# A hybrid RG-LRU and sliding-window attention layer: attention tiles regrouped around keys shifted by 64

**Profile.** One profiled execution on the slowest core, in us unless ns is written; L12 is line 12 of the kernel. 1 busy time (PEld: TensorE's weight loads), 2 busy tenths in 40 slices (PEclk: granted clock), 3 DMA queues, 4 the chain that ended last, 5 costly groups with the idle time before them and its releaser, 6 DMA issues.

```text
span 2405.2 us, 32769 instructions; the slowest of 8 cores (2394.8 to 2405.2 us)
## 1 busy us (share of the span) xinstructions
PE 2305.9 (96%) x11356; PEld 1073.8 (45%) x11560; DVE 1314.1 (55%) x1719; ACT 838.0 (35%) x1352; POOL 169.5 (7%) x317
## 2 busy tenths in 40 slices
PE   4899999999999999999999999989999999999998
PEld 3534444555544444444445444334444444444443
DVE  7545667688845365111684566568886451111167
ACT  4345566766620123110001656676664011100100
POOL 1000000000000000111000000000000000100100
PEclk9999999999999999999999999999999999999999
DMA  8334433344379977665875333334444886654573
GB/s 222 64 70 79 74 67 54 61 77 78 68 159 230 222 169 149 115 113 110 240 209 106 71 71 68 62 52 77 80 79 95 220 219 114 106 96 79 83 224 123
DMA packets 93520, 279.73 MB, mean 116 GB/s; under 512 B 29336, under 2 KB 40344, under 8 KB 80928
## 3 DMA queue, kind: packets, MB, share of 16 engines
q0 software_dynamic: 44928, 160.45, 39.6%
q1 hardware_dynamic: 48144, 116.65, 14.6%
q10 hardware_dynamic: 288, 0.52, 0.1%
HBM read 388.71 MB, written 37.75 MB: 177 GB/s over the span
## 4 chain that ended last, share of the span: by engine, by line
PE 86%; DVE 6%; issue 3%; DMA 2%; ACT 2%; SPq 1%; DVEq 0%; ACTq 0%; POOL 0%; POOLq 0%
PE ps L703 50%; PE ps L720 17%; PE ps L749 9%; PE ps L833 2%; PE ps L787 2%; DMA s_all<-x 2%; PE ps L814 1%; DVE s_all L1178 1%; PE ps L819 1%; PE ps L817 1%; SPq L1406 1%; PE ps L795 1%; PE ps L730 1%; DVE s_all L1208 1%; DVE s_all L1012 0%
## 5 line engine op out<-in xcount | busy, mean ns | idle before, releaser
L703 PE MATMUL ps<-s_all 128*128 128x512 bf16 (+2 forms) x6422 | 1387.0, 371 | 16.5 <-DVE s_all L1087 6.2
L703 PEld LDWEIGHTS ps<-s_all 128*128 128x128 bf16 x6560 | 634.4, 98 | 735.9 <-issue 53.3
L720 PE MATMUL ps<-s_all 128*128 128x512 bf16 x2004 | 448.1, 381 | 4.9 <-DVE s_all L1224 2.3
L1232 DVE SCALAR_TENSOR_TENSOR s_all<-s_all,ps 128x512 f32<-128x512 f32 x128 | 87.5, 686 | 539.9 <-PE ps L720 539.1
L981 ACT ACTIVATE s_all<-ps,s_all 128x512 f32<-128x512 f32 x128 | 87.8, 687 | 715.6 <-PE ps L703 709.5
L720 PEld LDWEIGHTS ps<-s_all 128*128 128x128 bf16 x2048 | 200.6, 98 | 245.2 <-issue 7.8
L893 ACT ACTIVATE s_all<-ps 128x512 bf16<-128x512 f32 x248 | 133.9, 592 | 286.4 <-PE ps L787 286.4
L749 PE MATMUL ps<-s_all 128*128 128x512 bf16 x1004 | 220.3, 379 | 4.9 <-DVE s_all L1240 3.8
L1328 POOL DMA_DIRECT2D s_all<-w_in x196 | 104.2, 532 | 1501.7 <-PE ps L703 1450.2
L749 PEld LDWEIGHTS ps<-s_all 128*128 128x128 bf16 x1024 | 100.0, 98 | 125.1 <-issue 4.7
L1116 DVE TENSOR_TENSOR s_all<-s_all 128x1024 bf16<-128x1024 bf16 x124 | 85.3, 688 | 101.5 <-ACT s_all L893 100.8
(11 more groups left out here) (101 smaller groups left out, 1786.3 us busy)
## 6 DMA issues: line engine op xcount, KB each, us to landing
s_all<-w_in POOLq DMA_DIRECT2D x196, 512.0 KB, 5.7
s_all<-x SPq DMA_DIRECT2D x32, 1024.0 KB, 9.0
s_all<-w_attn_out POOLq DMA_DIRECT2D x32, 512.0 KB, 6.1
s_all<-w_rnn_out POOLq DMA_DIRECT2D x32, 512.0 KB, 6.3
r_s<-s_all SPq DMA_DIRECT2D x16, 1024.0 KB, 5.4
s_all<-w_o POOLq DMA_DIRECT2D x32, 512.0 KB, 9.7
s_all<-r_s SPq DMA_DIRECT2D x16, 1024.0 KB, 6.5
out<-s_all SPq DMA_DIRECT2D x15, 1024.0 KB, 4.4
```

The costliest lines, as they stand in the source:

```text
L703: mm = e.matmul(bank[:, 0:n], lhsT=wt[:, kc, :], rhs=HT[ps][:, kc, cs:cs + n], start=kc == 0, stop=kc == 15)
L720: mm = e.matmul(bank, lhsT=wt[:, kc, :], rhs=src[:, kc, 512 * h:512 * h + 512], start=kc == 0, stop=kc == 15)
L1232: e.scalar_tensor_tensor(out=d, in0=d, scalar=1.0, in1=BK[plan.bank[key]], op0=ALU.add, op1=ALU.mult).then_inc(dve_y.sem, dve_y.step(key))
```

**Old kernel.**

| | before |
|---|---|
| three timed runs, us | 2547.01 (median), 2405.7, 2573.18 |
| the profiled execution, us | 2406.97 |
| its span on the slowest core, us | 2405.2 (cores: 2394.8 to 2405.2) |
| TensorE busy, us (share of the span) | 2305.9 (96%) |
| VectorE busy | 1314.1 (55%) |
| ScalarE busy | 838.0 (35%) |
| chain that ended last | TensorE 86%, VectorE 6%, issue 3%, DMA 2%, ScalarE 2% |
| granted TensorE clock, mean per core | 0.990 to 0.995 |

**Task.**

```python
def hybrid_layer(h, ...):                        # h: (8, 16 + 2048, 2048)
    z = h @ w_in + b_in                          # 12800 columns
    xr, gr, q, k, v, ga, mg = jnp.split(z, ...)
    hr = rg_lru(causal_depthwise_conv(xr, conv_w, conv_b), ...)
    y_a = (hr * jax.nn.silu(gr)) @ w_rnn_out
    q = rope(q.reshape(B, T, 32, 64), pos)
    k = rope(k.reshape(B, T, 4, 64), pos)
    o = sliding_window_sink_attention(q, k, v.reshape(B, T, 4, 64), sinks)
    y_b = (o * jax.nn.silu(ga)) @ w_attn_out
    mixed = g[..., :2048] * y_a + g[..., 2048:] * y_b        # g = sigmoid(mg)
    return layer_norm(ALPHA * h + mixed @ w_o + b_o, ...)

def sliding_window_sink_attention(q, k, v, sinks):
    # per block of 128 queries: 16 meta keys, the block before, the block itself
    band_ok = (jb <= qi) & (qi - jb < 128)
    s = where(mask, q @ kk.T / 8, NEG_INF)
    m = maximum(s.max(-1), sink)
    p = exp(s - m)
    return (p / (p.sum(-1) + exp(sink - m))) @ vv
```

**Change tried.** The key and value tiles get 64 columns or rows in front, so that a block's main tile holds the 128 keys from 64 before its first query. The rest of the band (64 older keys for the first 64 queries, the last 64 keys for the last 64), the meta keys and the sink share one more tile, KX, MKX and VX, which VectorE and ScalarE fill before the attention of each pass. Scores, sums and values then take a matmul of 512 columns and two of 256 per half, one exponential covers two banks, and the sink is an exponential written into the mask. The values are made in nine blocks instead of eight. The dense steps in the attention stage turn around two banks instead of three, a block's matmuls lie in one item (`early`) and its VectorE work in the other (`later`), and the first key head's items start three dense steps later.

```diff
-        def even(kh, n):
+        def early(kh, n):
             if n < 8:
-                scores(kh, n, 0)
-                meta_scores(kh, n)
-
-        def odd(kh, n):
-            if n < 8 and (ps, n) != (0, 0):
-                scores(kh, n, 1)
+                self.add("scores", (ps, kh, n))
             if n > 0:
                 self.add("weighted", (ps, kh, n - 1))
-                late.append(("heads", (ps, kh, n - 1)))
-
-        def attention(kh, groups):
+
+        def later(kh, n):
+            if n < 8:
+                self.add("mask", (ps, kh, n))
+            if n > 0:
+                self.add("heads", (ps, kh, n - 1))
+
+        def attention(kh, groups, lead=0.0):
             for n in range(9):
-                items.append(lambda n=n: even(kh, n))
-                items.append(lambda n=n: odd(kh, n))
-            pace[:] = [0.0, 18.0 / groups]
+                items.append(lambda n=n: early(kh, n))
+                items.append(lambda n=n: later(kh, n))
+            pace[1] = 18.0 / (groups - lead)
+            pace[0] = -lead * pace[1]
...
-            for b in range(8):
+            for b in range(9):
                 v_block(b)
-
+            self.add("carry", 1)
+            self.add("values", 1)
+
+        self.zpool = [0, 1]
         for kh in range(3):
-            attention(kh, (16.0, 16.0, 14.0)[kh])
+            attention(kh, (16.0, 16.0, 14.0)[kh], (3.0, 0.0, 0.0)[kh])
...
+    KX = sb([4, 8, 192], BF16, AT0)
+    MKX = sb([4, 8, 128], BF16, AT0 + 12288)
+    VX = [sb([8, 4, 64], BF16, AT0 + 20480 + 4096 * i) for i in range(2)]
...
+    SM, SX = psum[:, 1024:2048], psum[:, 2048:3072]
...
+                    for half in range(2):
+                        r0 = 64 * half
+                        take(2 + half)
+                        e.matmul(BK[2 + half].rearrange("p (a b) -> p a b", a=4), lhsT=KT[r0:r0 + 64, kh, q0 + 64:q0 + 192], rhs=q[r0:r0 + 64, :, q0:q0 + 128],
+                                 start=True, stop=True).then_inc(pe_s.sem, pe_s.step(key + ("m",)))
+                        freed[2 + half] = [(act_p, key + (0,))]
+                    for j in range(2):
+                        for half in range(2):
+                            r0 = 64 * half
+                            take(4 + half)
+                            mm = e.matmul(BK[4 + half].rearrange("p (a b) -> p a b", a=4)[:, :, 64 * j:64 * j + 64],
+                                          lhsT=KX[r0:r0 + 64, kh, n, 64 * (1 - j):64 * (1 - j) + 128],
+                                          rhs=q[r0:r0 + 64, :, q0 + 64 * j:q0 + 64 * j + 64], start=True, stop=True)
+                    mm.then_inc(pe_s.sem, pe_s.step(key + ("x",)))
...
                     for b, den in ((7, 1), (6, 0)):
                         take(b)
                         for half in range(2):
-                            e.matmul(BK[b][64 * half:64 * half + 64, :], lhsT=ones[:] if den else vc, rhs=ptc[:, half, :], start=True, stop=False)
-                        if not alone:
+                            e.matmul(BK[b][64 * half:64 * half + 64, :], lhsT=(sum_m0 if alone else sum_m) if den else Vt[:, n + 1, kh, :], rhs=pm[:, half, :],
+                                     start=True, stop=False)
+                        for j in range(2):
                             for half in range(2):
-                                e.matmul(BK[b][64 * half:64 * half + 64, :], lhsT=ones[:] if den else vp, rhs=ptp[:, half, :], start=False, stop=False)
-                        for half in range(2):
-                            mm = e.matmul(BK[b][64 * half:64 * half + 64, :], lhsT=ON[0:72, 2 * kh + half, :] if den else VM[0:72, kh, half, :],
-                                          rhs=pm[0:72, :], start=False, stop=True)
+                                mm = e.matmul(BK[b][64 * half:64 * half + 64, :].rearrange("p (a b) -> p a b", a=4)[:, :, 64 * j:64 * j + 64],
+                                              lhsT=(sum_x1 if j else sum_x00 if alone else sum_x0) if den else VX[j][:, n, kh, :],
+                                              rhs=px[:, half, :, 64 * j:64 * j + 64], start=False, stop=j == 1)
...
+                    for which in range(2):
+                        w.wait_ge(pe_s, key + ("mx"[which],))
+                        e.activation(out=PT[n % 2][which].rearrange("p a b -> p (a b)"), in_=(SM, SX)[which], func=AF.Exp, scale=0.125).then_inc(
+                            act_p.sem, act_p.step(key + (which,)))
...
+                    if ps == 1:
+                        for tb in range(5, 8):
+                            w.wait_ge(y_out[tb % 3], (0, tb))
+                        w.wait_ge(dve_o, (0, 7, 0))
+                        for c in range(2):
+                            w.wait_ge(move_of((1, "k", c)), (1, "k", c))
+                    w.wait_ge(dve_carry, ("last keys", "first keys")[1 - ps])
+                    e.tensor_copy(out=KX[:, :, :, 64:128], in_=KM[:].unsqueeze(2).broadcast_to([128, 4, 8, 64]))
+                    e.tensor_copy(out=KX[:, :, :, 0:64], in_=KT[:, :, 128:128 + NT].rearrange("p a (b c) -> p a b c", b=8)[:, :, :, 64:128])
+                    e.tensor_copy(out=KX[:, :, :, 128:192], in_=KT[:, :, 0:NT].rearrange("p a (b c) -> p a b c", b=8)[:, :, :, 0:64]).then_inc(
+                        dve_carry.sem, dve_carry.step(("keys", ps)))
+                    w.wait_ge(c_in["cstb"], 0)
+                    e.tensor_copy(out=MKX[:].rearrange("p a b c -> p (a b) c"), in_=mask_x.unsqueeze(1).broadcast_to([128, 32, 128])).then_inc(
+                        dve_carry.sem, dve_carry.step(("masks", ps)))
+                elif kind == "values":
+                    w.wait_ge(dve_v, (key, "v", 8))
+                    w.wait_ge(dve_carry, ("masks", key))
+                    vm = VM[:].unsqueeze(1)
+                    e.tensor_copy(out=VX[0][0:64], in_=vm[0:64].broadcast_to([64, 8, 4, 64]))
+                    e.tensor_copy(out=VX[1][64:128], in_=vm[64:128].broadcast_to([64, 8, 4, 64]))
+                    e.tensor_copy(out=VX[0][64:128], in_=Vt[64:128, 0:8, :, :])
+                    e.tensor_copy(out=VX[1][0:64], in_=Vt[0:64, 2:10, :, :]).then_inc(dve_carry.sem, dve_carry.step(("values", key)))
```

More of the change, by code:

```diff
@@ L22 @@
 MOVES = 12
+KW = 128 + NT
 BASE, END = 20608, 229368
@@ L113, in one @@
     def one(self, ps):
-        late, items = [], []
+        items = []
         pace = [0.0, 1.0]
         def item():
-            ready = late[:]
-            late.clear()
             if items:
                 items.pop(0)()
-            for s in ready:
-                self.add(*s)
         def drain():
-            while items or late:
+            while items:
                 item()
@@ L347, in one @@
             v_block(7)
+            v_block(8)
             self.add("consts", 0)
@@ L354, in one @@
             q_chunk(0, 1, 1)
+            self.add("carry", 0)
+            self.add("values", 0)
         else:
@@ L492, in emit @@
     sin_d = din("sin_t", [128, NMETA + SEQ])
-    sink_d = din("sink_rows", [8, 512])
-    cb_d = din("cst_b", [128, 384 + 512], BF16)
+    sink_d = din("sink_rows", [2, 32])
+    cb_d = din("cst_b", [128, 384 + 320], BF16)
     out_d = nc.dram_tensor("out", [SEQ, D], F32, kind="ExternalOutput").ap()
@@ L523, in emit @@
     cst = bump([516], F32)
-    cstb = bump([896], BF16)
+    cstb = bump([704], BF16)
     cln = bump([160], F32)
@@ L528, in emit @@
     hbra, hbri, lam, bv_bc = cst[:, 180:196], cst[:, 196:212], cst[:, 212:228], cst[:, 228:484]
-    identb, mask_c, mask_p = cstb[:, 0:128], cstb[:, 128:256], cstb[:, 256:384]
-    ON = cstb[:, 384:896].rearrange("p (a b) -> p a b", a=8)
+    identb, mask_m, mask_x = cstb[:, 0:128], cstb[:, 128:256], cstb[:, 256:384]
+    sum_m, sum_m0, sum_x1, sum_x0, sum_x00 = [cstb[:, 384 + 64 * i:448 + 64 * i] for i in range(5)]
     hbin_c = bump([100], F32)
@@ L533, in emit @@
     eps_t, one_t = bump([1], F32), bump([1], F32)
-    ones = bump([64], BF16)
+    sinks = bump([4, 8], F32)
     halo = bump([16, 3], F32)
@@ L542, in emit @@
     KTP = bump([4, 128], BF16)
[L543 to L546, removed]
+    VtP = bump([2, 4, 64], BF16)
+    KM = bump([4, 64], BF16)
+    VM = bump([4, 64], BF16)
     ring0 = top[0]
@@ L576, in emit @@
     wv_f = sb([16, 256], BF16, F0 + 8192)
[L577 to L580, removed]
+    KT = sb([4, KW], BF16, F0 + 20480)
+    Vt = sb([10, 4, 64], BF16, F0 + 29696)
+    PT = [[sb([2, 512], BF16, F0 + 34816 + 4096 * i + 2048 * j) for j in range(2)] for i in range(2)]
+    lts = [sb([512], F32, F0 + 43008), sb([512], F32, F0 + 18432)]
+    KX = sb([4, 8, 192], BF16, AT0)
+    MKX = sb([4, 8, 128], BF16, AT0 + 12288)
+    VX = [sb([8, 4, 64], BF16, AT0 + 20480 + 4096 * i) for i in range(2)]
     ogt = sb([512], F32, F0 + 16384)
@@ L600, in emit @@
     LG, LB = sb([D], F32, AT0 + 24576), sb([D], F32, FE - 8192)
-    BK = [nc.alloc_psum_tensor(f"ps{i}", [128, 512], F32)[:] for i in range(8)]
```

(133 more changed lines are left out.)

23 lines of the change are left out of this document (5 added, 18 removed).

**Effect.** The kernel now needs 0.71% less time.

| | before | after |
|---|---|---|
| median of five runs each, us | 2408.01 | 2390.71 |
| ratio after / before, 95% interval | | 0.9929 [0.9915, 0.9942] |
| the profiled execution, us | 2406.97 | 2390.71 |
| span of the eight cores, mean, us | 2399.8 | 2384.1 |

Single executions in which one die runs at a lower clock are left out of the ratio; two of the three timed runs shown ahead of the prediction were such. The kernel became 0.7% faster, about 17 us; a second measurement on another occasion gave 0.9931 [0.9911, 0.9951].

The account below looks back on a forecast made before the run. The prediction took TensorE to bound the kernel where the change acts. Its terms, -48 - 5 + 4 + 12 + 12 = -25 us from about 2406 us, gave 2380 us, 8 times in 10 between 2350 and 2405.

Parts of the forecast that it names:

- Less matmul work: TensorE in attention: a block falls from 2.62 to about 1.9 us, gaining 0.75 us on 64 blocks, 48 us.
- the ninth value blocks: TensorE, making the values: a ninth value block per pass adds 2 x 16 x 0.121 = 4 us.
- The first scores' wait for a transfer: Start of attention: the head start of three groups should hide the 5.5 us wait at the first scores.
- VectorE's preparation before attention: Before attention in each pass: VectorE copies about 20,000 elements per partition, some 13 us; half shows, 12 us in the sum.
- Two banks: Dense groups: about ten of 24 query chunks in attention lack covering TensorE items, 1 to 1.5 us each: 12 us.
- The rival: VectorE lags at all 24 query chunks, 2.7 us each, both preparations in full: +42 us, 2448 us; chance of slower 0.08.

**Why the prediction was right, and which terms of its sum were not.**

The kernel became 0.7% faster, ratio 0.9929 [0.9915, 0.9942], about 17 us where 25 were forecast. The main cause: TensorE works nearly without a break in attention, and the change takes 53 us of work off it; 25 us of that came back as idle time and 13 us as a lower clock, mostly because the dense groups turn around two banks of PSUM instead of three. The terms erred in both directions, so that the sum came out as near as it did is in part luck.

- **Less matmul work (forecast 48 us, less 4 for the ninth value blocks): right in kind, undersized.** The forecast had a block fall from 2.62 to 1.9 us; it fell from 2.39 to 1.53, and both ends of the estimate were too high. The 2.62 took in a hole in the trace: a dense group shown with 15 of its 16 matmuls seemed to start 0.23 us late. The 1.9 counted 0.45 us for one change to and from the dense groups, taken from the same stretch, and 0.12 to 0.14 us for a 256-column pair. A pair took about 0.11, so three pairs of 512 columns at 0.22 us and six of 256 make 1.32 us, and 0.21 us are left for the change. Over the whole kernel TensorE's work at full clock fell by 53 us with the value blocks in it, so 57 without, 0.9 us a block. That such work comes off the end was tested: leaving out two 512-column pairs per block in the kernel before took some 24 of the 28 us they occupy.
- **The first scores' wait for a transfer (5.5 us): right,** it is gone; but another wait took its place, as the next term shows.
- **VectorE's preparation before attention (12 us for both passes): the mechanism was right in the first pass only, and there it replaced an older wait.** The copies and what goes with them took 7.6 us, not 13: a copy of 2,048 elements takes 0.68 us, as long as a mask over 1,024. The queries' rotary work stands behind them, and TensorE waited 4.94 us, with the granted clock at 0.50 for 6.8 us around the end of the wait. The kernel before waited 5.52 us in the same place, for the first scores' transfer, with as long a stretch at 0.50.

In the kernel after, VectorE's last copies before attention and the rotary operations behind them (timeline: start us, us, engine, line, operation):

```profile
129.41 0.69 DVE L1128 COPY s_all<-s_all 64x2048 bf16<-64x2048 bf16 x1
130.11 0.69 DVE L1129 COPY s_all<-s_all 64x2048 bf16<-64x2048 bf16 x1
130.72 0.74 DVE L1074 SCALAR_TENSOR_TENSOR s_all<-ps,s_all 128x512 f32<-128x512 f32 x1
131.38 0.73 DVE L1075 SCALAR_TENSOR_TENSOR s_all<-ps,s_all 128x512 f32<-128x512 f32 x1
```

The second pass has a like wait, 5.08 us, but there VectorE stood 10.96 us for a transfer of earlier queries, and the kernel before had 4.33 us in the same place. Ahead of attention TensorE waited 10.0 us in all in the kernel after and 11.7 in the kernel before (4.33, 5.52 and 1.82), where the forecast added 7 us. The Trainium skill, "VectorE: DVE Perf Modes", section "The perf-mode tier table", gives 693 ns for a copy of 2,048 bf16 elements in SBUF and 1224 ns for an operation on two tensors of that size; the trace agrees for the copy (0.68 us), and has the other only at half the size (0.69 us). The prediction had priced copies at the mask's rate.

- **Two banks (12 us): the mechanism held, the size did not.** The forecast was about ten waits of 1 to 1.5 us, the length of the two rotary reads themselves. Inside attention the rotary waits came to 21.5 us (31.5 in all, less the two of 4.94 and 5.08 ahead of it): nine of 1.21 to 2.58 us, 2.1 on average, and seven under 0.8; the kernel before had none there. So the number was about right and the length was not, because the forecast left out what stands ahead of the reads. ScalarE's exponentials come late behind the gate's functions, VectorE's masks behind those, and the rotary reads that free the bank behind the masks: up to 2.58 us. With two banks as its only change the kernel before had 21.8 us more idle time and took 25 us longer, in one execution. Moving the two reads of the first bank up in VectorE's order won back some 20 us on the kernel after (ratio to the kernel before 0.9847 [0.9827, 0.9866], against 0.9931 [0.9911, 0.9951] without the move), and nothing on the kernel before with its three banks (1.0006 [0.9995, 1.0017]).
- **Not in the sum: the clock, 13 us.** The step that failed is the one that counted a wait as its length. After a wait of 2.58 us the granted clock was 0.50, and 16 matmuls took 5.30 us in place of 3.63. On the slowest core five rotary waits of 2.29 to 2.58 us were each followed by 16 matmuls in 5.30 us, 8 us in all beyond their usual time; after three of 1.63 to 1.97 us the 16 took 3.61. TensorE spent 50.2 us busy at half clock, 24.9 before. The Trainium skill, "TensorE: Matmul & The Clock Gate", section "A second HAM failure mode: psum-queue depth-cycling", tells of a kernel in which TensorE idles briefly between groups that turn around PSUM banks and its clock goes up and down for it; this trace agrees, with 50.2 us at half clock against 24.9.
- **Not in the sum: the masks, 8 us.** The value matmuls' wait for masks rose from 4.2 to 11.9 us. Most of that lies at the end of attention in each pass, where the last blocks' masks stand behind two convolutions on VectorE: 5.30 and 4.72 us, 2.70 and 1.55 before. A third wait, of 1.89 us, came earlier in the first pass. This is read from the traces; it was not tried by itself.
- **The rival, slower by 42 us with a wait of 2.7 us at each of 24 query chunks and both preparations in full,** did not come: only nine waits of over 1 us showed inside attention, none as long as 2.7, and the preparations added nothing to the waits ahead of it.

Sum by the traces, means of eight cores: -57 + 4 of matmuls, +25 of idle time and +13 of clock make -15 us; the mean span moved by -15.7. The predicted -25 had 44 us of matmul gain where 53 came, 19 us of waits where 25 came, and nothing for the clock where 13 us came.

**What to carry to other kernels.**

When a change buys its gain with a PSUM bank, look at who frees the banks that are left and what stands ahead of that reader in its engine's order; here two such reads, moved up, won back some 20 us, though the wait for the masks behind them grew by 5. On a TensorE-bound kernel a wait can cost more than its length, since the matmuls behind it may run at half clock. Before pricing a stretch of a timeline, count its matmuls: a missing record looks like 0.2 us of work. Split a measured time into idle time, clock and work before explaining it: the three can move in opposite directions.

**What the runs showed of the hardware that was not expected.**

- A wait of 2.58 us cost TensorE 1.67 us more in the group behind it (16 matmuls in 5.30 us, 3.63 at full clock). Over the whole kernel, 25 us more idle time came with 25 us more of work at half clock, 13 us of time; with two banks in the kernel before, 21.8 us more idle time came with only 8.1 us more at half clock.
- A bank's worth of exponentials cost 592 ns, an exponential over two banks 1,018 ns: 166 ns less than two. What that brings at the end was not tried by itself; ScalarE is busy for 34% of the span.

```profile
L887 ACT ACTIVATE s_all<-ps 128x1024 bf16<-128x1024 f32 x128 | 123.7, 1018 | 191.7 <-PE ps L780 191.6
```

- Two 256-column matmuls on the two halves of the array took 0.11 us together, as little per column as a pair of 512.
